# Hybrid decoder layer on 8 cores: row loads around the decode stage, first mixer's norms, and PSUM banks of two outputs moved

### What does this kernel compute?

```python
def rms_norm(x, g):
    xf = x.astype(jnp.float32)
    y = xf * lax.rsqrt(jnp.mean(xf * xf, axis=-1, keepdims=True) + EPS)
    return (y * g.astype(jnp.float32)).astype(x.dtype)

def swiglu(x, w_in, w_out):
    gate, up = jnp.split(x @ w_in, 2, axis=-1)
    return (jax.nn.silu(gate) * up) @ w_out
...
    x = x + 0.5 * rms_norm(swiglu(rms_norm(x, ln_ffn1_pre), w_ffn1_in, w_ffn1_out), ln_ffn1_post)
    xn = rms_norm(x, ln_mix_pre)
    q_swa, k_swa, v_swa, q_mem, x_rnn, g_rnn = jnp.split(xn @ w_in, IN_SPLITS, axis=-1)
    # o_swa: sliding-window attention with sinks; o_mem: attention over 256 memory rows;
    # o_rnn: causal conv, RG-LRU scan, gelu gate
    o = jnp.concatenate([o_swa, o_mem, o_rnn], axis=-1) @ w_out
    x = x + rms_norm(o, ln_mix_post)
    x = x + 0.5 * rms_norm(swiglu(rms_norm(x, ln_ffn2_pre), w_ffn2_in, w_ffn2_out), ln_ffn2_post)
```

### What does the change do?

Five things are altered. The first row block of a tile next to the decode stage, and the decode rows themselves, are loaded a few steps sooner: at the sixth-last step "U" of the tile before, at decode step 12, and at decode step 18 for the decode rows' residual. In the first pass, the loads of tile 0's mixed rows and the nine steps "op" that norm them are placed at other output parts. Even row blocks of the mixer's output use banks 4 and 5 in this order, odd ones banks 6 and then 5. In the last pass, the decode rows' feed-forward output goes to bank 4 instead of one of banks 0 to 3.

```diff
--- before.py
+++ after.py
@@ -31,8 +31,8 @@
           (1, [5], False), (1, [6], False), (1, [7], True)]
 
 KEEP_AT = [("g", 0, b) for b in (7, 8, 9, 10, 11, 12, 14, 16, 18, 20, 21)] + [("o", j, 2) for j in range(6)]
-FIRST_ROWS_AT = [("o", 3, 5), ("o", 4, 5), ("o", 6, 2), ("o", 7, 2)]
-FIRST_NORMS_AT = [("o", 5, 0), ("o", 5, 3), ("o", 6, 0), ("o", 6, 3), ("o", 7, 0), ("o", 7, 3), ("o", 8, 0), ("o", 8, 2), ("o", 8, 5)]
+FIRST_ROWS_AT = [("o", 3, 2), ("o", 4, 2), ("o", 5, 5), ("o", 6, 5)]
+FIRST_NORMS_AT = [("o", 4, 4), ("o", 5, 1), ("o", 5, 4), ("o", 6, 1), ("o", 6, 4), ("o", 7, 1), ("o", 7, 4), ("o", 8, 1), ("o", 8, 4)]
 LAG = 4
 FIRST_SQ_AT = [("g", 0, 1), ("g", 0, 2), ("u", 0, 2), ("u", 0, 2)]
 FIRST_XN_AT = [("u", 0, 2), ("g", 0, 3), ("u", 0, 3), ("u", 0, 3)]
@@ -175,6 +175,11 @@
     if ev[0] == "U":
         return ev[2] % 4 == 3 and 1 <= ev[2] // 4 <= 12
     return ev[0] == "S" and ev[1] in (9, 18)
+
+
+def mixer_banks(s):
+
+    return 4 + s % 2, s % 2
 
 
 def matmuls(pt):
@@ -572,18 +577,19 @@
             nxt = tile_next(t)
             if n == NU - 6:
                 out.append(("post", 1, t, 0))
-                if nxt is not None and nxt != SMP:
+                if nxt is not None:
                     out.append(("pre", 1, nxt, 0))
+        elif ev[0] == "S":
+            if ev[1] == 12:
+                out.append(("pre", 1, tile_next(SMP), 0))
+            elif ev[1] == 18:
+                out.append(("post", 1, SMP, 0))
         elif ev[0] == "op":
             _, prev, t, k = ev
             if t is not None:
-                if k == 0 and (prev == SMP or t == SMP):
-                    out.append(("pre", 1, t, 0))
                 if k % 2 == 0 and 1 <= k // 2 + 1 < subs(t) and prev is not None:
                     out.append(("pre", 1, t, k // 2 + 1))
             if prev is not None:
-                if k == 0 and prev == SMP:
-                    out.append(("post", 1, prev, 0))
                 if k == 0 and subs(prev) > 1:
                     out.append(("post", 1, prev, 1))
                 if k in (3, 5) and subs(prev) > 1:
@@ -619,7 +625,7 @@
             elif ev[0] == "meml":
                 xs_order.append((("pre", 3, 0, 0), 4))
                 xs_order.append((("pre", 3, 0, 1), 3))
-            elif ev[0] in ("op", "U"):
+            elif ev[0] in ("op", "U", "S"):
                 for job in sec_loads(ev):
                     xs_order.append((job, (4, 6)[job[3] % 2] if job[0] == "pre" else (3, 5)[job[3] % 2]))
     held = {}
@@ -817,8 +823,11 @@
             g = gT1 if x == 1 else gT0[:]
             if b == 0:
                 bk.i += bk.i % 2
-                banks_at[("out",) + job] = bk.take(pe, bk.i % 4, (gathered, job))
-                bk.i += 2
+                if p:
+                    banks_at[("out",) + job] = bk.take(pe, SB[0], (gathered, job))
+                else:
+                    banks_at[("out",) + job] = bk.take(pe, bk.i % 4, (gathered, job))
+                    bk.i += 2
             k = banks_at[("out",) + job]
             for fc in range(WALK_PART[b], WALK_PART[b + 1]):
                 n = piece_no(p, 11 + fc // 4)
@@ -881,12 +890,13 @@
                             rg_dve.wait_ge(pe, ("o", prev, c))
                     for i in range(2):
                         (wmix_cast if prev == MIX_ORDER[0] else wmix_in)[i].wait_ge(pe, ("out", prev))
-                for half in range(2):
-                    bk.take(pe, SB[half], (ss_done, job), (ytmp_done, job))
+                pk, first = mixer_banks(s)
+                for half in (first, 1 - first):
+                    bk.take(pe, pk + half, (ss_done, job), (ytmp_done, job))
                     for ch in range(8):
                         lt = omixS[:, ch, :] if prev == SMP else omixT[:, ch, s * 128:(s + 1) * 128]
                         c0 = ch * 1024 + half * 512
-                        m = pe.matmul(ps[0:pn, SB[half], :], lhsT=lt, rhs=wmix[:, c0:c0 + 512], start=ch == 0, stop=ch == 7)
+                        m = pe.matmul(ps[0:pn, pk + half, :], lhsT=lt, rhs=wmix[:, c0:c0 + 512], start=ch == 0, stop=ch == 7)
                 out_mm.then_inc(m, job)
 
         def proj(t, k):
@@ -1173,7 +1183,7 @@
                 return final_sq()
             _, g, ti, s = job
             pn = rows(ti)
-            pk = SB[0] if g == 1 else banks_at.get(("out",) + job, 0)
+            pk = mixer_banks(s)[0] if g == 1 else banks_at.get(("out",) + job, 0)
             if ti == SMP and g != 1:
                 gathered.wait_ge(act, job)
                 src = halves(tmp_of(job)[0:pn])
@@ -2041,6 +2051,8 @@
                     small_out[4].then_inc(sp.dma_start(out=o_h_p, in_=hlast[:]), "h_p", 16)
 
         def sample(k):
+            for job in sec_loads(("S", k)):
+                load_x(job)
             if k == 0:
                 res_done.wait_ge(sp, ("post", 1, AHEAD, 3))
                 rg_dve.wait_ge(sp, ("o", AHEAD, 1))
```

### What did one profiled run look like?

One profiled execution on the slowest core, in us unless ns is written; L12 is line 12 of the kernel. 1 busy time (PEld: TensorE's weight loads), 2 busy tenths in 40 slices (PEclk: granted clock), 3 DMA queues, 4 the chain that ended last, 5 costly groups with the idle time before them and its releaser, 6 DMA issues.

```text
span 2383.5 us, 39972 instructions; the slowest of 8 cores (2365.2 to 2383.5 us)
## 1 busy us (share of the span) xinstructions
PE 2325.9 (98%) x13594; PEld 1152.2 (48%) x13594; DVE 1223.5 (51%) x2403; ACT 1009.6 (42%) x2134; POOL 200.6 (8%) x475
## 2 busy tenths in 40 slices
PE   6999999999999999999999999999899999999998
PEld 3665444444444444444444444444344444444584
DVE  4333447545753755475467547553336753754333
ACT  3131236434742752465256327433235732753111
POOL 2011100110010001001000100010000010000000
PEclk9999999999999999999999999999999999999999
DMA  8999875885876858769686573786856556558552
GB/s 180 223 225 216 277 214 193 249 265 161 254 246 213 245 157 264 251 185 253 210 244 218 189 260 142 222 251 191 271 185 222 197 209 236 191 159 263 180 197 89
DMA packets 94743, 512.19 MB, mean 215 GB/s; under 512 B 14176, under 2 KB 14592, under 8 KB 53776
## 3 DMA queue, kind: packets, MB, share of 16 engines
q1 hardware_dynamic: 81584, 427.14, 52.8%
q0 software_dynamic: 7632, 47.32, 13.0%
q10 hardware_dynamic: 5328, 35.17, 4.4%
HBM read 483.61 MB, written 93.20 MB: 242 GB/s over the span
## 4 chain that ended last, share of the span: by engine, by line
PE 88%; DMA 6%; ACT 2%; issue 2%; DVE 1%; POOL 0%; ACTq 0%; SPq 0%; DVEq 0%; POOLq 0%
PE ps L763 40%; PE ps L805 19%; PE ps L754 7%; PE ps L914 6%; PE ps L793 4%; PE ps L889 4%; DMA xsb<-x_mid 3%; PE psT L948 2%; PE psT L728 2%; DMA y_prompt<-xsb 1%; PE ps L963 1%; PE ps L931 1%; PE ps L910 1%; DMA arena<-mem_vp 1%; DMA ring<-scr_ff 1%
## 5 line engine op out<-in xcount | busy, mean ns | idle before, releaser
L763 PE MATMUL ps<-xF,ring 128*128 128x512 bf16 x4928 | 1126.9, 381 | 2.9 <-DMA ring<-w_ff 2.7
L763 PEld LDWEIGHTS ps<-xF,ring 128*128 128x128 bf16 x4928 | 470.3, 98 | 556.2 <-issue 31.6
L805 PE MATMUL ps<-ring,gT 128*128 128x512 bf16 x2068 | 471.4, 379 | 4.0 <-DMA ring<-scr_ff 2.5
L1524 DVE SCALAR_TENSOR_TENSOR tb<-tb,ps 128x512 f32<-128x512 f32 (+1 forms) x352 | 241.8, 687 | 439.7 <-ACT tb L1208 359.0
L1208 ACT ACTIVATE tb<-ps 128x512 f32<-128x512 f32 x308 | 183.9, 597 | 436.0 <-PE ps L763 426.7
L1528 DVE TENSOR_TENSOR gT<-tb,ps 128x512 bf16<-128x512 f32 (+1 forms) x330 | 227.5, 689 | 171.0 <-PE ps L763 139.8
L805 PEld LDWEIGHTS ps<-ring,gT 128*128 128x128 bf16 x2068 | 196.0, 98 | 230.3 <-issue 11.9
L1184 ACT ACTIVATE junk<-ps 128x1024 bf16<-128x1024 f32 (+1 forms) x96 | 98.2, 1023 | 301.1 <-PE ps L805 192.1
L1275 ACT ACTIVATE arena<-ps,ust 128x256 bf16<-128x256 f32 (+1 forms) x384 | 177.2, 472 | 70.4 <-DVE ust L1575 41.8
L1818 POOL TENSOR_SCALAR stat<-stat 128x1 f32<-128x1 f32 (+1 forms) x199 | 47.6, 239 | 1783.1 <-ACT junk L1184 1040.2
L914 PE MATMUL ps<-xM,wmix 128*128 128x512 bf16 x704 | 166.3, 379 | 1.3 <-DVE arena L1489 1.3
(11 more groups left out here) (212 smaller groups left out, 1839.6 us busy)
## 6 DMA issues: line engine op xcount, KB each, us to landing
ring<-scr_ff SPq DMA_DIRECT2D x238, 1024.0 KB, 8.6
xsb<-x_mid SPq DMA_DIRECT2D x96, 512.0 KB, 6.5
xsb<-x_prompt SPq DMA_DIRECT2D x64, 512.0 KB, 8.8
x_mid<-xsb SPq DMA_DIRECT2D x48, 512.0 KB, 8.6
ring<-w_ff POOLq DMA_DIRECT2D x17, 1024.0 KB, 13.9
scr_ff<-ring SPq DMA_DIRECT2D x17, 1024.0 KB, 15.6
scr_ff<-w_ff POOLq DMA_DIRECT2D x17, 1024.0 KB, 13.1
arena<-x_mid SPq DMA_DIRECT2D x32, 512.0 KB, 7.2
```

What stands on the lines that cost most here:

```text
L763: m = pe.matmul(ps[:, k, :], lhsT=w[:, kc, c0:c0 + 128], rhs=x[:, kc, 0:NT], start=kc == 0, stop=kc == 7)
L805: m = pe.matmul(ps[0:pn, pk + half, :], lhsT=lt, rhs=out_piece(n)[:, fc % 4, half * 512:(half + 1) * 512], start=fc == 0, stop=fc == NFC - 1)
L1524: i = dve.scalar_tensor_tensor(out=t, in0=t, scalar=1.0, in1=gate, op0=ALU.add, op1=ALU.mult)
```

### How long did it take before?

| what | value |
|---|---|
| median of 3 runs | 2390.66 us (2389.17 to 2828.88) |
| the profiled execution | 2384.99 us; its slowest core (7) spans 2383.5 us |
| spans of cores 0 to 7 | 2381.9, 2369.0, 2365.2, 2380.7, 2367.8, 2378.4, 2369.6, 2383.5 us |
| mean granted TensorE clock | 0.995 to 0.996 on every core |
| TensorE busy on core 7 | 2325.9 us, 98% of the span |
| VectorE, ScalarE, GpSimd busy | 1223.5, 1009.6, 200.6 us |
| DMA | 512.19 MB at a mean of 215 GB/s |

### What was predicted before the run?

TensorE, busy 98% of the span, bounds the kernel. Wait and clock 9.3 + 2.0 = 11.3 us plus small waits 5.6, at most 16.9; less 4 and 1, gain 12: 2390.7 - 12 = 2378.7; predicted 2378.5 us, between 2370 and 2390.

### What happened to the run time?

New time over old: 0.9955, so close to no change.

The changed kernel takes 2381.91 us (median of 7 runs) against 2390.72 us of the kernel before (7 runs): a ratio of 0.9955, with a 95% interval of 0.9942 to 0.9968. The gain is 8.8 us, somewhat short of the 12 us named, and the time lies inside the predicted range. There it took 2376.03 us against 2388.7 us, a ratio of 0.9947 (0.9928 to 0.9967).

What follows compares the result with a forecast made beforehand.

Steps and rivals of the forecast that it cites:

- the 12 us named: Whole kernel: gain left of at most 16.9 us after taking back 4 us and 1 us.
- the largest item: End of decode stage: TensorE waits 9.30 us for tile 6's first row block; the early load removes it.
- 10.1 us on core 5 and 10.0 us on core 0: Other cores were said to have the same wait, so the slowest core moves with the rest.
- a store of output rows of 25.23 us: End of decode stage: SyncE stood behind it, so tile 6's first block was asked for only at 1700.79 us.
- The term for the clock: After the first block's wait: seven matmuls at 456 ns against 229 ns, transposes 1.01 us; some 2 us in all.
- The price of the second block: Tile 6's second block, still asked for at the first "op" step, is needed some 7 us sooner: 4 us back.
- The small waits: First mixer's norms 2.0 us, decode rows 2.1 us, last pass's bank space 1.5 us: together 5.6 us, less 1 us.
- the 4.6 us of the sum: What the prediction had for the change's parts other than the early first block.
- The banks alone gave nothing, as predicted: Split banks take nothing long from the path, as waits on them are about a microsecond.
- The prediction's way to a slower kernel: Early loads ahead of weight pieces, one piece late twice by 6 us, second block's wait kept: about 2400 us; slower 0.01.

Runs made afterwards that it cites:

- the same series: The changed kernel timed again without edit, beside its variants on one chip, against the kernel before: 2376.03 us against 2388.7 us, ratio 0.9947.

### Why was the prediction right, and where it was off?

**What the change gives comes from one load.** The main cause of the shorter time is that the first row block of tile 6 is asked for during the decode stage and not after it. Before, TensorE waited for it 5.7 to 9.7 us on all eight cores and then ran at half clock; with this load alone moved that wait was gone and the kernel took 2379.19 us against 2388.7 us (ratio 0.996, 0.9945 to 0.9974), and the mean span of the cores fell by 7.5 us. With all other parts of the change and this load put back, it took 2380.67 us and showed the wait of 8.4 to 12.0 us again. The prediction named this wait as the largest item, and it was: from 1697 to 1760 us TensorE's waits fell from 8.4 to 2.5 us on the mean core, 5.9 us of the 9.0 us that its waits fell by in all. It gave the wait as 10.1 us on core 5 and 10.0 us on core 0; these are TensorE's longest waits for a row block in those cores' traces and lie in the first 205 us, and at this place the two cores wait 9.7 and 9.5 us.

**Why the load was late: mostly its place, not the store.** The prediction said that SyncE, which issues its list in order, stood behind a store of output rows of 25.23 us. This step holds only in part. While that store was under way SyncE issued five other transfers, and it stood 3.2 us for the store (2.9 to 3.2 us on cores 0, 3, 5 and 7). On cores 1, 2, 4 and 6 it stood for no store there, and TensorE still waited 5.7 to 8.9 us, against 8.5 to 9.7 us on the other four. On all eight cores the load was issued within 2 us of the moment at which ScalarE began to stand for it, and took 12.9 to 16.1 us to land. The forecast did not suffer, as a load asked for some tens of microseconds sooner is clear of both. In the changed kernel the store counts for the second row block: the four cores that SyncE kept waiting 3.3 to 4.5 us for it (1, 2, 5 and 7) have 3.7 to 5.0 us of TensorE's wait, and the others, kept at most 1.3 us, have 0 to 2.1 us. The Trainium skill, "DMA: Bandwidth & Descriptors", in "Rules for kernel authors", advises to issue the DMA early, compute, and wait on its semaphore late; by that rule the trace agrees, as the second block's load issued 36 us sooner (1661.64 instead of 1697.49 us) left no wait where 3.74 us had been.

**The term for the clock was of the right size.** It was put at 2 us behind a wait of 9.3 us. After a wait of 9.68 us, in the kernel with the first block's load put back, 26 matmuls of 512 columns took 7.76 us; at the 221 ns each that 32 of them take at full clock (7.07 us) they would have taken 5.74 us. That is 2.0 us, and the transposes cost 0.4 us more (1.01 us instead of 0.61 us). It is not in proportion to the wait: behind the wait of 3.74 us that the changed kernel keeps, 32 matmuls took 8.76 us, so 1.7 us are lost there too. The granted clock was 0.57 from 1717 to 1721 us behind that wait, and 0.53 from 1719 to 1723 us behind the 9.3 us of the kernel before. The two levels that are seen, matmuls at full and at about half rate, are the 2.4 and 1.2 GHz that the Trainium skill gives in "TensorE: Matmul & The Clock Gate", "What's actually happening"; the seven matmuls right after the wait before took 456 ns each.

**The price of the second block was seen ahead.** The prediction took back 4 us, because the second block's square, scaling and transpose come due sooner and its load does not. In the changed kernel that wait is 0 to 5.0 us, 2.5 us on average over 1697 to 1760 us. Asked for ahead as well, the time fell by 6.5 us more, to 2369.51 us (ratio 0.9923), and by 3.5 us in the mean span. The mean fits the 4 us of the sum; what the slowest core lost to it was more, as 3.7 us of wait bring 1.7 us of clock with them. With the first block's load alone moved it was another load that cost TensorE time at this place: 0.5 to 4.0 us on seven cores, behind the decode rows' residual, which the whole change loads sooner.

**The small waits: some were traded, not removed.** The prediction counted 5.6 us of them and took 1 us off. The wait of 1.5 us in the last pass went. The 2.0 us in the first mixer's norms left 1.3 us of others in its place. The 2.1 us for the decode rows went, and 1.8 us now stand in the same stretch on the slowest core, most of them for the decode stage's cached keys. With the first block's load put back, the other parts were still worth 4.3 us on the mean core, near the 4.6 us of the sum. That is in part luck: by that kernel's trace the three stretches of these waits gave 3.4 us on the mean core (0.7, 1.1 and 1.6 us), and 1.3 us came from 300 to 1500 us, where the prediction counted nothing. On the slowest core the other parts were worth 8.0 us, because they shorten most the cores that were last: with them and without the first block's early load, the distance between fastest and slowest core was 12.7 us, where it had been 20.0 us. (In the changed kernel it is 15.2 us.) The prediction took one core's trace for all and had no term for this.

**The parts do not add up on the slowest core.** 9.5 us and 8.0 us alone make 17.5 us, the whole gives 12.7 us in the same series. In mean spans 7.5 and 4.3 us make 11.8 us against 10.8 us for the whole, so the parts nearly add up on the mean core, and it is the maximum over cores that does not. The predicted 12 us lies between the 8.8 us of the first series and the 12.7 us of the second, whose intervals overlap.

**The banks alone gave nothing, as predicted, but not for the reason given.** The prediction said that waits on them are about a microsecond and not long. On core 7 they sum to 3.3 us, and the third bank does remove them. Alone it is worth nothing all the same (2391.34 against 2390.09 us, ratio 1.0007, 0.9994 to 1.002), since TensorE then waits more for the row blocks of its transposes: 10.3 us of such waits from 300 to 1500 us on that kernel's slowest core, and 7.9 us of waits of all kinds there on the mean core, where the kernel before had 6.2 us. Why these rows come later for TensorE is open, as with the same banks the changed kernel has 2.0 us of such waits at most on a core.

What stays open: TensorE's waits inside the decode stage are 1.7 us longer on average in the changed kernel (5.3 to 6.9 us). Most of this is the wait for weight pieces, 2.8 us on the mean core before and 4.0 us after. It is 3.9 us with the first block's load put back and 3.2 us with that load alone moved, so most of it does not come from that load; which of the other parts it comes from was not run. The prediction's way to a slower kernel, weight pieces late by 6 us twice, is seen only in this small form. Nor was it run which of the moved norms, the sooner decode rows and the output in bank 4 shortens the last cores most.

### What carries over to other kernels?

Where one engine issues loads and stores in one fixed order, a late load is cured by its place in that list: compare the time from its issue to the step that needs it with the time that it takes to land (12.9 to 16.1 us here), and move all loads that are asked for at the same step, not only the first. What the issuing engine really stood for is read from its own waits, not from the length of the transfer that the chain names (3.2 us of 25.23 us here). Here the first was worth 9.5 us, and with the second the gain was half as large again (19 instead of 13 us). A short wait removed for TensorE pays only if what comes next is ready, and on several cores the effect has to be priced on the core that is last, for which the mean over cores is the steadier measure.

### What was not expected of the hardware?

A store of 512 KB to the output takes 5.6 us from issue to landing in the median of the 31 of its kind in the kernel before, yet the one ahead of the late loads took 25.23 us in the kernel before, 26.50 us in the changed one and 26.14 us with the first block's load put back. SyncE's timeline of the changed kernel, core 5, shows what had been issued just ahead of it:

```profile
1654.26 5.50 SPq L2021 DMA_DIRECT2D ring<-scr_ff  x4
...
1661.17 1.18 SPq L2021 DMA_DIRECT2D ring<-scr_ff  x2
...
1670.02 0.32 SPq L2021 DMA_DIRECT2D ring<-scr_ff  x1
1670.46 0.42 SPq L2009 DMA_DIRECT2D y_prompt<-xsb  x1
```

Seven weight pieces of 1 MB went out within 16 us. At the 297 GB/s that the engines moved in the same stretch before, 7.3 MB take 24.7 us, so by this estimate a good part of them was still to be moved when the store was issued. The store was not alone in this: from 1650 to 1700 us the weight pieces of the changed kernel's core 5 took 20.7 us in the median, where they take 9.6 us in the median of its whole run. That the queue ahead is the whole of the delay was not tested. A wait on a store should be priced by the row of the engine that waits, not by the median of its kind.

The half clock costs nearly the same behind a wait of 3.7 us (1.7 us) as behind one of 9.7 us (2.0 us on the matmuls).
